# Prefix of a hybrid layer: c products in PSUM banks of their own, the own block's decay from running sums by DMA

## Chip, cores, metric

The kernel runs on the 8 cores of one Trainium2 chip, each core working on its own block of 128 tokens. The time is that of the slowest core in microseconds. Engines: PE (TensorE), DVE (VectorE), ACT (ScalarE), POOL (GpSimd), SP (SyncE, here only an issuer of DMAs).

## What is computed

One layer on x (1024 tokens, width 1024): RMS norm and input projection, sliding-window attention and a Mamba-2 branch side by side, their projections gated and added, then an expert retrieval and a gated embedding. The change touches the Mamba-2 branch:

```
xbc = silu(causal_conv(xbc, conv_w) + conv_b)             # 4 taps
dt  = softplus(dt_raw + dt_bias);  A = -exp(a_log)
a   = cumsum(dt * A) within a chunk
decay_in = exp(where(causal, a[t] - a[s], -inf))
y_diag = ((C B^T) * decay_in) @ (x * dt)                  # within the chunk
states = B^T @ (x * dt * exp(a_end - a));  y_off = (C @ prev) * exp(a)
```

Each core takes its own 128 tokens as one chunk (the own block) and the seven blocks before it as the source of its state.

## The kernel before

The program has three stages, prefix, mix and peer, written as one instruction list for each engine in `prefix_stage`, `mix_stage` and `peer_stage`; the order on each engine is written out by hand, and engines wait for each other on counted semaphores. The prefix runs over 24 conv tiles of 128 channels in the order `TILES`: b0 b1 b2 c0 c1 b3 c2 c3, then x0 to x15 (tile 8 is x0, `X_AT`). b and x tiles are products over all 1024 tokens, with weights and input split in a high and a low part: 48 matmuls of 512 columns (L356). c tiles need the last 131 tokens only: 8 products in plain float32 (L452, 16 passes in the trace). Products alternate between two pairs of PSUM banks by the parity of the tile number (`bank`), and `multiply(n)` waits until tile n-2 is evacuated, c tile or not.

DVE evacuates tile n with the scale of the norm (L724), convolves it with four operations (L739, L744) and makes the low part of later weights (`split`, L690). `EVACUATE_NEXT` has it evacuate c0 in the middle of the convolution of b2, and c2 in the middle of that of b3. ACT applies silu (L614, L618, L620) and makes the high part of weights (L580). PE then turns each b and x tile by eight transposes into the bank pair `turn` (L469); ACT copies turned b tiles out (`keep_b`, L626), DVE the x tiles (`scale_x`, L806). `TURN_B` says behind which tile a b tile is turned.

Step sizes: PE's dt products (L441) lie in the banks `small` and `sums`; DVE copies them as rows (L754), PE turns them with L475 into `small`, DVE adds the bias (`ask_exps`), ACT makes exponentials and a logarithm (`dt_exps`, `dt_log`), POOL does the softplus and running sums of later blocks (L331 to L350) and sets `steps_ready`. Behind x0, `sum_steps` (L483 to L485) sums over the tokens and ACT makes exponentials of it (`decays`).

Decay within the own block, for each of four groups of eight heads: DVE multiplies the 0/1 mask `upto` by the steps (`spread_steps`, L788, 128 x 1024), PE multiplies the mask `later` by it in two products of 512 columns into `small` (`segments`, L505), ACT takes the exponential of each (`segment_decays`, L653), DVE multiplies by C B^T (`weigh_decay`, L795). `segments` runs in PE's order behind the first two x tiles of a group, the first of all behind x0. `sum_tile` (L518, L522) reads the decays. Behind the prefix, the weights of the mix stage stream in from the moment that x15's first pass is done (`rest_used`).

## Time and profile before

| what | value |
|---|---|
| time, median of 3 runs | 925.2 us (924.59 to 926.55) |
| profiled execution | 925.9 us |
| its span, slowest core (all cores 916.0 to 924.4) | 924.4 us |
| PE busy | 782.3 us, 85% of the span |
| DVE, ACT, POOL busy | 569.7, 297.8, 175.0 us |
| chain that ended last | PE 52%, DMA 22%, DVE 11%, issue 7%, ACT 5% |

Busy time of an engine is not its share of the end: the chain of work is what tells which wait counted. The prefix ends at some 344 us of the span, the mix stage at about 480, the rest is the expert stage, bound by gathers. All windows, timelines and chains below are of core 0, the slowest.

### The profile page before, as it was taken

To read this page: it belongs to the slowest core of one execution; us is meant where nothing else is said; L and a number is where in the kernel's file an instruction comes from. 1 tells how busy PE (TensorE), PEld (TensorE's weight loads), DVE (VectorE), ACT (ScalarE), POOL (GpSimd) and SP (SyncE) were. 2 spreads that over 40 slices of the span, in tenths; PEclk is the share of its full clock that TensorE was granted. 3 is DMA by queue.
4 is the path that set the end of the run, shared out by engine and by line. 5 is a ranking of instruction groups with operands and counts; after the bars stand their busy time and mean duration, and the time that the engine had idled before them with its cause. 6 is when DMAs were issued, how large, how long until landed. Compare 5 with 4: busy or idle time off the path is not lost.

```text
span 924.4 us, 10181 instructions; the slowest of 8 cores (916.0 to 924.4 us)
## 1 busy us (share of the span) xinstructions
PE 782.3 (85%) x3092; PEld 513.5 (56%) x3092; DVE 569.7 (62%) x1016; ACT 297.8 (32%) x517; POOL 175.0 (19%) x171
## 2 busy tenths in 40 slices
PE   8999999999999999999982767786778777677687
PEld 6677788888888866666872324342433324223235
DVE  6485766666576546769856664565556565575454
ACT  7244422232222217768631120131212121122423
POOL 0405100000000000000003323333343233334250
PEclk9999999999999999999997779799888879978699
DMA  8602201011000298997999999999999999999991
GB/s 248 174 23 92 92 23 46 24 46 45 25 23 1 69 295 269 331 321 244 323 330 338 319 333 336 336 339 341 335 338 335 340 330 333 336 327 306 340 355 60
DMA packets 31094, 210.81 MB, mean 228 GB/s; under 512 B 4448, under 2 KB 6064, under 8 KB 11456
## 3 DMA queue, kind: packets, MB, share of 16 engines
q0 software_dynamic: 19488, 135.93, 43.7%
q1 hardware_dynamic: 11408, 74.23, 24.4%
q8 instruction: 26, 0.43, 0.2%
q14 instruction: 28, 0.23, 0.1%
q10 hardware_dynamic: 144, 0.00, 0.0%
HBM read 209.59 MB, written 0.55 MB: 227 GB/s over the span
## 4 chain that ended last, share of the span: by engine, by line
PE 52%; DMA 22%; DVE 11%; issue 7%; ACT 5%; POOL 2%; DVEq 0%; ACTq 0%; SPq 0%; POOLq 0%
DMA peer_rows<-in_peer_uv,peer_expert 21%; PE prefix_odd_banks L356 11%; PE peer_expert_acc L1748 11%; PE banks L356 11%; PE prefix_sums L518 3%; DVE peer_rows L1958 3%; PE banks L1069 2%; PE prefix_turn L469 2%; PE banks L1088 2%; PE banks L1089 2%; PE banks L1090 2%; PE banks L387 2%; POOL peer_rows L1642 1%; DVE prefix_conv L744 1%; DVE split_input L1445 1%
## 5 line engine op out<-in xcount | busy, mean ns | idle before, releaser
L1748 PE MATMUL peer_expert_acc<-peer_rows,peer_diagonal 128*128 128x512 f32 x508 | 271.2, 695 | 119.5 <-ACT peer_diagonal L1828 119.4
L1642 POOL DMA_INDIRECT peer_rows<-in_peer_uv,peer_expert x126 | 144.0, 1143 | 647.7 <-DVE peer_expert L1898 389.1
L1748 PEld LDWEIGHTS peer_expert_acc<-peer_rows,peer_diagonal 128*128 128x128 f32 x508 | 110.9, 225 | 272.5 <-issue 272.4
L1958 DVE SCALAR_TENSOR_TENSOR peer_rows<-peer_rows,peer_h 128x1024 f32<-128x1024 f32 x128 | 155.0, 1224 | 124.6 <-DMA peer_rows<-in_peer_uv,peer_expert 122.3
L1823 ACT ACTIVATE peer_hidden<-peer_hidden 128x4 f32<-128x4 f32 (+1 forms) x41 | 8.4, 205 | 300.8 <-DVE peer_rows L1958 300.8
L356 PE MATMUL banks<-split_input,prefix_w_hi 128*128 128x512 f32 x320 | 90.6, 403 | 3.4 <-DVE split_input L697 1.6
L356 PE MATMUL prefix_odd_banks<-split_input,prefix_w_hi 128*128 128x512 f32 x320 | 91.6, 408 | 0.0
L744 DVE SCALAR_TENSOR_TENSOR prefix_conv<-prefix_padded,prefix_taps,prefix_conv 128x1024 f32<-128x1024 f32 x60 | 77.1, 1285 | 6.4 <-DVE prefix_padded_c L724 0.4
L356 PEld LDWEIGHTS banks<-split_input,prefix_w_hi 128*128 128x128 f32 x320 | 59.5, 188 | 20.3 <-issue 6.9
L356 PEld LDWEIGHTS prefix_odd_banks<-split_input,prefix_w_hi 128*128 128x128 f32 x320 | 60.5, 190 | 17.6 <-issue 3.9
L356 PE MATMUL banks<-split_input,prefix_w_lo 128*128 128x512 f32 x160 | 50.8, 398 | 0.0
L356 PE MATMUL prefix_odd_banks<-split_input,prefix_w_lo 128*128 128x512 f32 x160 | 50.5, 396 | 0.0
L1828 ACT ACTIVATE peer_diagonal<-const_identity,peer_active 128x128 f32<-128x128 f32 x127 | 41.6, 391 | 18.5 <-DVE peer_active L1964 18.0
L580 ACT ACTIVATE prefix_w_hi<-prefix_w_raw 128x1024 fp32r<-128x1024 f32 x20 | 21.1, 1056 | 72.0 <-PE prefix_odd_banks L356 37.4
L1445 DVE TENSOR_TENSOR split_input<-stream,mix_high 128x2048 fp32r<-128x2048 f32 x16 | 36.1, 2286 | 3.4 <-ACT mix_high L1282 3.4
L1069 PE MATMUL banks<-stream,halo_h 128*128 128x512 f32 x80 | 35.7, 595 | 0.0
L356 PEld LDWEIGHTS banks<-split_input,prefix_w_lo 128*128 128x128 f32 x160 | 30.3, 190 | 7.4
L356 PEld LDWEIGHTS prefix_odd_banks<-split_input,prefix_w_lo 128*128 128x128 f32 x160 | 30.3, 190 | 7.4
L1282 ACT ACTIVATE mix_high<-stream 128x2048 fp32r<-128x2048 f32 x16 | 29.8, 1911 | 11.6 <-PE banks L1090 11.6
L724 DVE TENSOR_TENSOR prefix_padded<-prefix_odd_banks,prefix_rstd 128x1024 f32<-128x1024 f32 x10 | 12.2, 1223 | 33.9 <-PE prefix_odd_banks L356 33.7
L618 ACT ACTIVATE prefix_conv<-prefix_conv 128x1024 f32<-128x1024 f32 x16 | 17.0, 1061 | 45.6 <-DVE prefix_conv L744 45.5
L724 DVE TENSOR_TENSOR prefix_padded<-banks,prefix_rstd 128x1024 f32<-128x1024 f32 x10 | 12.2, 1225 | 26.5 <-PE banks L356 24.2
(357 smaller groups left out, 1080.3 us busy)
## 6 DMA issues: line engine op xcount, KB each, us to landing
stream<-in_w_stream SPq DMA_DIRECT2D x25, 2048.0 KB, 12.8
prefix_w_raw<-in_w_xbc SPq DMA_DIRECT2D x24, 512.0 KB, 3.5
prefix_staging<-in_x_t SPq DMA_DIRECT2D x8, 512.0 KB, 6.4
peer_rows<-in_peer_uv,peer_expert POOLq DMA_INDIRECT x126, 11.1
halo_h<-in_x_t SPq DMA_DIRECT2D x1, 1024.0 KB, 8.2
bias<-scratch_rel_row POOLq DMA_DIRECT2D x1, 1024.0 KB, 7.9
experts_keys<-in_peer_keys SPq DMA_DIRECT2D x1, 1024.0 KB, 13.2
halo_h<-in_w_ple SPq DMA_DIRECT2D x1, 1024.0 KB, 10.4
```

Of the source, the lines that this page charges most:

```text
L356: mm = pe.matmul(bank(n)[:, half * HALF:(half + 1) * HALF], w[:, order(n) % 2, k * P:(k + 1) * P], h[:, k, half * HALF:(half + 1) * HALF], ...
L518: pe.matmul(sums[:, slot, :], b_nat[:, c, g, :], x_scaled[:, j % 2, c, :], start=(c == 0), stop=(c == OWN - 1))
L580: act.activation(w_hi[:, order(n) % 2, :], w_raw[:, n % RAW, :], ACT.Copy).then_inc(high, 1)
L724: link(dve.tensor_tensor(place, bank(n)[:, 0:cols], rstd[:, T - cols:], ALU.mult))
L744: ins = dve.scalar_tensor_tensor(out=out, in0=source[:, k:k + count], scalar=tap[:, k:k + 1], in1=out, op0=ALU.mult, op1=ALU.add)
L1069: mm = pe.matmul(banks[:, o % 2, :], halo_h[:, k, P:], stream.columns(c, k), start=(k == 0), stop=(k == KD - 1))
L1282: act.activation(high_part(c, half), stream.place(c)[:, HALVES[half], :], ACT.Copy).then_inc(high_made, 1)
L1445: dve.tensor_tensor(stream.rest(c)[:, half, :], stream.place(c)[:, half, :], high_part(c, i).bitcast(F32), ALU.subtract).then_inc(rest_mad ...
L1642: pool.indirect_dma_start(rows[:, slot % RING, :], None, a["peer_uv"], bass.IndirectOffsetOnAxis(ap=expert[:, slot:slot + 1], axis=0)).the ...
L1748: mm = pe.matmul(expert_acc[:, half, :], diagonal[:, slot % DIAGONALS, :], rows[:, slot % RING, D + half * HALF:D + (half + 1) * HALF], st ...
L1828: act.activation(diagonal[:, slot % DIAGONALS, :], const.identity, ACT.Copy, scale=active[:, slot:slot + 1]).then_inc(diagonal_made, 1)
L1958: dve.scalar_tensor_tensor(out=u, in0=u, scalar=1.0, in1=h[:], op0=ALU.mult, op1=ALU.mult, accum_out=hidden[:, slot:slot + 1]).then_inc(do ...
```

## The change

It has two parts. First, c tiles get banks of their own: c0 and c2 in `sums`, c1 and c3 in `small`; b and x tiles alternate by their order among themselves and wait for the tile two before in that order. `EVACUATE_NEXT` is gone; DVE evacuates tiles strictly in turn. Tile b1 is turned behind c0, not behind b0. `ask_exps` runs directly behind the evacuation of b2, `dt_exps` ahead of the first `keep_b`, and `dt_log` behind silu of b2.

Second, the eight `segments` products go. `sum_steps` gets one product more, the running sums of the own block with heads as rows. ACT copies it to `sum_rows`, POOL stores it to a scratch in DRAM and loads it back, one group of eight heads at a time, to all 128 partitions (`later_sums`, two buffers of 512 KB). DVE takes the minimum with each token's own sum (`own_sum`), ACT the exponential of it less the own sum, head by head with `neg_own` as bias: eight operations of 128 x 128 for a group, all behind the second x tile of the group.

```diff
-EVACUATE_NEXT = {2: 2, 5: 1}
-TURN_B = {2: (0, 1), 5: (2,), X_AT: (5,)}
+TURN_B = {2: 0, 3: 1, 5: 2, X_AT: 5}
...
         def bank(n):
-            return flat((odd_banks if n % 2 else banks)[:, :, :])
+            if not is_c(n):
+                return flat((odd_banks if order(n) % 2 else banks)[:, :, :])
+            return small[:, 0:C_COLS] if TILES[n][1] % 2 else flat(sums[:, :, :])[:, 0:C_COLS]
...
+            pool.wait_ge(row_ready, 3)
+            pool.dma_start(sums_dram, sum_rows).then_inc(row_stored, 16)
+            pool.wait_ge(row_stored, 32)
+            for g in range(GROUPS):
+                if g >= 2:
+                    pool.wait_ge(segments_read, 2 * (g - 1))
+                heads = sums_dram[HEADS_PER_GROUP * g:HEADS_PER_GROUP * (g + 1), :].rearrange("h t -> (h t)")
+                pool.dma_start(flat(later_sums[:, g % 2, :, :]), heads.partition_broadcast(P)).then_inc(sums_in[g % 2], 16)
...
             def multiply(n):
-                pe.wait_ge(evacuated, n - 1)
                 if is_c(n):
+                    g = TILES[n][1]
+                    if g < 2:
+                        pe.wait_ge((dt_rows_ready, dt_asked)[g], 1)
+                    else:
+                        pe.wait_ge(evacuated, TILES.index(("c", g - 2)) + 1)
...
+                pe.wait_ge(evacuated, SPLIT[order(n) - 2] + 1)
                 pe.wait_ge(low, order(n) + 1)
...
             def sum_steps():
+                pe.wait_ge(evacuated, X_AT)
...
+                pe.matmul(small[0:SSM_HEADS, HALF // 2:HALF // 2 + P], step[:, OWN, :], const.upto,
                           start=True, stop=True).then_inc(steps_summed, 1)
...
-            def segments(g, r):
-                n = 2 * g + r
-                pe.wait_ge(steps_spread, g + 1)
...
-                pe.matmul(small[:, :], const.later, steps_in[:, 4 * r:4 * r + 4, :].rearrange("p a b -> p (a b)"),
-                          start=True, stop=True).then_inc(segments_made, 1)
...
             def decays():
                 act.wait_ge(steps_summed, 1)
+                own = small[:, OWN * SSM_HEADS:BLOCKS * SSM_HEADS]
+                act.activation(sum_rows, small[0:SSM_HEADS, HALF // 2:HALF // 2 + P], ACT.Copy).then_inc(row_ready, 1)
+                act.activation(own_sum, own, ACT.Copy)
+                act.activation(neg_own, own, ACT.Copy, scale=-1.0)
...
+            def segment_decays(g):
+                act.wait_ge(steps_spread, g + 1)
...
+                for h in range(HEADS_PER_GROUP):
+                    head = HEADS_PER_GROUP * g + h
+                    ins = act.activation(decay[:, g % 2, h, :], later_sums[:, g % 2, h, :], ACT.Exp, bias=neg_own[:, head:head + 1])
+                    if h % 4 == 3:
+                        ins.then_inc(segments_read, 1)
...
             def spread_steps(g):
+                dve.wait_ge(sums_in[g % 2], 16 * (g // 2 + 1))
+                part = later_sums[:, g % 2, :, :]
+                heads = own_sum[:, HEADS_PER_GROUP * g:HEADS_PER_GROUP * (g + 1)]
+                dve.tensor_tensor(part, part, heads.unsqueeze(2).to_broadcast([P, HEADS_PER_GROUP, P]), ALU.min
+                                  ).then_inc(steps_spread, 1)
```

The first `spread_steps` stands in DVE's order behind `mask_cb` of tile 8 and ahead of the evacuation of tile 9; it stood behind the convolution of tile 7 before.

## Rows read from the trace of the kernel before

**Rows 1.** Windows of 50 us: busy time by engine, clock, DMA
```profile
core 0: us, PE busy (x) PEld busy (x) DVE busy (x) ACT busy (x) POOL busy (x), PEclk, DMA share, GB/s
50.00:100.00 50.00, 45.89 (x237) 38.55 (x236) 35.09 (x46) 19.46 (x27) 15.00 (x20) 0.93 0.20 64
150.00:200.00 50.00, 50.00 (x253) 40.97 (x253) 33.01 (x34) 13.85 (x16) 0.00 (x0) 1.00 0.10 32
```

**Rows 2.** Timeline of PE, 62 to 75 us: start, us, operation, [idle before <-releaser]
```profile
62.82 1.94 PE L475 MATMUL prefix_small<-prefix_fold,prefix_square 64*128 64x32 f32 x16 [0.28 <-DVE prefix_square L755]
64.69 1.81 PE L469 MATMUL prefix_turn<-const_identity,prefix_conv 128*128 128x128 f32 x8
67.66 1.94 PE L469 MATMUL prefix_turn<-const_identity,prefix_conv 128*128 128x128 f32 x8 [1.16 <-ACT prefix_b_nat L626]
69.39 3.10 PE L452 MATMUL prefix_odd_banks<-halo_h,prefix_w_raw 128*128 128x131 f32 x16
72.33 1.95 PE L452 MATMUL banks<-halo_h,prefix_w_raw 128*128 128x131 f32 x16
74.03 1.19 PE L356 MATMUL prefix_odd_banks<-split_input,prefix_w_hi 128*128 128x512 f32 x4
```

**Rows 3.** Windows of 2 us, columns as in rows 1
```profile
66.00:68.00 2.00, 0.84 (x5) 0.47 (x4) 1.55 (x2) 0.92 (x1) 0.00 (x0) 0.50 0.00 0
70.00:72.00 2.00, 2.00 (x13) 2.00 (x12) 0.00 (x0) 0.62 (x1) 0.00 (x0) 0.57 0.00 0
```

**Rows 4.** Timeline of PE, 86 to 109 us
```profile
90.01 2.02 PE L452 MATMUL prefix_odd_banks<-halo_h,prefix_w_raw 128*128 128x131 f32 x16 [1.86 <-DVEq L725]
92.84 1.17 PE L356 MATMUL banks<-split_input,prefix_w_hi 128*128 128x512 f32 x4 [0.81 <-DVEq L725]
...
108.14 1.10 PE L505 MATMUL prefix_small<-prefix_square,const_later 128*128 128x512 f32 x2 [1.12 <-ACT prefix_grown L643]
```

**Rows 5.** Chain of work in order of time; last, one row of PE's timeline
```profile
150.28 11.24 PE banks L356 x48
...
164.35 0.91 PE prefix_small L505 x2
...
135.62 0.56 PE L522 MATMUL prefix_sums<-prefix_staging 128*128 128x64 f32 x4
```

**Rows 6.** Timeline of DVE, 120 to 145 us
```profile
120.53 1.22 DVE L724 TENSOR_TENSOR prefix_padded<-prefix_odd_banks,prefix_rstd 128x1024 f32<-128x1024 f32 x1 [7.03 <-PE prefix_odd_banks L356]
...
122.94 4.06 DVE L744 SCALAR_TENSOR_TENSOR prefix_conv<-prefix_padded,prefix_taps,prefix_conv 128x1024 f32<-128x1024 f32 x3
...
131.45 0.69 DVE L795 TENSOR_TENSOR prefix_staging<-prefix_staging,prefix_causal_cb 128x512 f32<-128x512 f32 x1 [1.12 <-ACT prefix_staging L653]
...
142.91 1.22 DVE L788 TENSOR_TENSOR prefix_square<-const_upto,prefix_step 128x1024 f32<-128x1024 f32 x1
```

**Rows 7.** Timeline of ACT, 46 to 115 us
```profile
46.82 3.30 ACT L606 ACTIVATE halo_h<-halo_h,prefix_gain 128x256 f32<-128x256 f32 x8
...
75.93 1.28 ACT L631 ACT_TABLE_LOAD   x1
77.23 0.42 ACT L631 ACTIVATE prefix_work<-prefix_work 128x256 f32<-128x256 f32 x1
...
114.60 0.60 ACT L653 ACTIVATE prefix_staging<-prefix_small 128x512 f32<-128x512 f32 x1
```

**Rows 8.** Timeline of POOL, 35 to 96 us
```profile
35.28 1.21 POOL L323 DMA_DIRECT2D bias<-scratch_rel_row  x1 [1.85 <-DMA scratch_rel_row<-prefix_c_own]
...
77.83 0.87 POOL L331 TENSOR_SCALAR prefix_work<-prefix_work 128x256 f32<-128x256 f32 x1 [32.54 <-ACT prefix_rate L633]
...
91.73 4.16 POOL L350 TENSOR_TENSOR prefix_after<-prefix_after,prefix_step 128x32 f32<-128x32 f32 x6
```

**Rows 9.** DMA issues: queue, kind, count, KB each, median us to landing
```profile
bias<-scratch_rel_row POOLq DMA_DIRECT2D x1, 1024.0 KB, 7.9
...
experts_gain_row<-in_ffn_gain_row SPq DMA_DIRECT2D x1, 512.0 KB, 13.9
```

More of the change, by code:

```diff
@@ L236, in prefix_stage @@
         weight = sb("weight", [P, BLOCKS, SSM_HEADS])
-        grown = sb("grown", [P, SSM_HEADS])
+        grown, own_sum, neg_own = (sb(what, [P, SSM_HEADS]) for what in ("grown", "own_sum", "neg_own"))
+        sum_rows = sb("sum_rows", [SSM_HEADS, P])
         odd_banks = ps("odd_banks", [P, 2, HALF])
@@ L246, in prefix_stage @@
         a_in = [sem(f"a_in{b}") for b in range(DEPTH)]
+        sums_in = [sem(f"sums_in{b}") for b in two]
         (gain_in, small_in, wdt_in, taps_in, high, low, product, evacuated, convolved, silued, turned, b_kept, skipped,
@@ L484, in sum_steps @@
                 pe.matmul(small[:, 0:earlier], const.ones, flat(after[:]), start=False, stop=True)
-                pe.matmul(small[:, earlier:earlier + SSM_HEADS], const.upto, step[:, OWN, :],
+                pe.matmul(small[:, earlier:earlier + SSM_HEADS], const.upto, step[:, OWN, :], start=True, stop=True)
+                pe.matmul(small[0:SSM_HEADS, HALF // 2:HALF // 2 + P], step[:, OWN, :], const.upto,
                           start=True, stop=True).then_inc(steps_summed, 1)
@@ L727, in convolve @@
             def convolve(n):
[L729 to L730 removed]
+                evacuate(n)
+                if n == 2:
+                    ask_exps()
                 if n >= 3:
@@ L2070, in build_layer @@
         states_added, product, x_t_kept = (program.semaphore(what) for what in ("states_added", "mix_product", "x_t_kept"))
-        prefix = prefix_stage(nc, program, a, const, stream, banks, halo_h, rstd_col, y, bias, rel_row, product, states_added)
+        prefix = prefix_stage(nc, program, a, const, stream, banks, halo_h, rstd_col, y, bias, rel_row, sums, product, states_added)
         experts, x_t = ExpertInputs(nc, ctx, halo_h), sb("x_t", [P, KD, P])
```

64 lines of the change are left out of this document (20 added, 44 removed).

## The prediction, made before the changed kernel ran

> **What bounds the kernel now.** First the windows by stage [rows 1]. In 50 to 100 us TensorE (PE) is busy 45.89 of 50 us, in 150 to 200 us all 50.00, while VectorE (DVE) and ScalarE (ACT) have 33 and 14 us of work there. So in the prefix a microsecond of PE work removed, or of PE idleness closed, is a microsecond of time, as long as nobody else becomes late. Later stages hang on the prefix by semaphores alone (the weight stream starts when the last conv tile's first pass is through, the expert gathers when the routing is known), and no clock time holds them; I carry a shift of the prefix's end through to the end at full size.
>
> Then PE's timeline between 62 and 75 us [rows 2]. After the products of step sizes (L475) and the first turned B tile, PE sits idle 1.16 us until ACT has copied that tile out of PSUM; the second turned tile and c0 follow at half speed: eight transposes take 1.73 us from start to start, c0's sixteen matmuls 2.94, the next c tile's sixteen 1.70. The granted clock [rows 3] is 0.50 (1.2 GHz) all through 66 to 68 us, when PE worked 0.84 of 2 us, and 0.57 at 70 to 72; that is full speed (2.4 GHz) from 71.7 on. Third, PE between 86 and 109 us [rows 4]: c3 waits 1.86 us and x0 0.81 us for the evacuation of the c tile two places back, and the first segment product 1.12 us for the decays' exponentials. Fourth, the steady part [rows 5]: each segment product stands in a chain of back-to-back PE work with 0.91 us.
>
> **The change part by part, on PE.**
> The eight segment products go: 8 x 0.91 = 7.3 us [rows 5] (the first took 1.10 [rows 4]).
> The wait of the first one for the exponentials goes with it: 1.12 us; x1's matmuls wait for nothing of that sort (the weights' low part and b3's evacuation are older).
> c tiles in banks of their own: c3 now waits for c1's evacuation, done some 10 us earlier, and x0 for b2's. Idle time of 1.86 + 0.81 = 2.7 us goes.
> Turned tile 1 moves behind c0, so that ACT's copy of tile 0 lies under c0. The idle 1.16 us goes if the copy is ready. ACT now does the step sizes' exponential first. DVE asks for it directly behind b2's evacuation: PE's L475 ends at 64.76, two DVE operations of 1.0 us together end at 65.9, ACT's table load 1.28 and exponential 0.42 [rows 7] end at 67.7, the rates' at 67.9, and the copy (0.92) at 68.8. PE has turn 0 to 66.5 and c0 to 69.0 (clock back) or 69.4 (not back). It is just covered; without the cover each late microsecond would count.
> The clock: with the idle gap closed, PE is busy from 62.8 us on. My estimate is that full speed returns half way through c0, at 68.3 us, between 66 (already low) and 71.7. Then c0 loses 0.5 us of its 2.94 and the turned tile 1 takes 0.87 for 1.73: 1.35 us gained. The lower bound is nothing (the level stays to 71.7), the upper all of c0 at full speed: 1.24 + 0.86 = 2.1.
> Drain: a burst that ends in idleness holds PE longer than its pitch, 1.95 against 1.70 us for c1's sixteen matmuls [rows 2]; four closed gaps give some 4 x 0.2 = 0.7 us.
> Added to PE: one product of 32 by 128 for the running sums by rows. Nearest row: the segment product, two passes of 512 columns in 0.91 us [rows 5]; a quarter of the columns is 0.1 to 0.3; I take 0.2.
> Sum: 7.3 + 1.1 + 2.7 + 1.2 + 1.35 + 0.7 - 0.2 = 14.15, of which some 7.9 us by the end of x1's products (120.4 becomes 112.5) and 0.9 us at each of seven later products. I take 14.1.
>
> **What must stay hidden.** POOL's chain of step sizes begins at 67.8 for 77.83 [rows 8], but its logarithm comes only behind silu of b2 on ACT: convolve(2) is no longer stopped by a c evacuation, ends at 71.1, a table load, silu, copy and a table load later the log is there at 75.5. From there POOL's rest takes some 13 us, as before up to the end of the last additions at 95.9 [rows 8], so it ends at 88.7. PE needs it behind x0 and a turned tile, at 99.4. So this part is worth nothing by itself; it only gives room (without it, 95.9 would just do). POOL and DVE now overlap in other operations; DVE is ready with the weights of x0 at 81, x0 can start at 87.3 (was 92.84).
> The new path: sums by rows at 100.5, ACT's copy behind split(10) and a turned tile 101.0, POOL's store 0.5 and landing 1.85 [rows 8], POOL issues two broadcasts of 512 KB at 103.5 and 104.7. Nearest rows for landing: 7.9 us for 1 MB in small pieces and 13.9 for a broadcast of the same size while the stream ran [rows 9]; the queues are nearly empty at 105, so 4 to 8 us, 108 to 112. DVE waits for it with nothing else to do, for its tile 8 is done at 107.6 and x1's product comes at 112.5 (before it sat idle 7.03 us there [rows 6]). Behind this wait on DVE stand evacuation of x1, its convolution, scale_x and weigh_decay. The minimum over 128 x 1024 costs what the removed multiplication of that shape did, 1.22 us [rows 6].
> ACT: eight exponentials of 128 x 128 with a bias column for two of 128 x 512 (0.60 each) [rows 7]. Eight scaled copies of 128 x 256 took 3.30; with half the columns 1.8 to 2.5 in all. They lie behind one table load instead of two. DVE's weigh_decay behind them ended 5.1 us after the convolution (127.0 and 132.1 [rows 6]) and will to within 0.6 us, since it was the second half, already at that place, that set its end. PE read the decays at 135.6 [rows 5], 8.6 us after the convolution, 7.7 without the product between: 2 us and more in hand. I cost it at nothing; between -0.3 and +1 us for each of four groups if not.
> The later broadcasts (groups 2 and 3) have 40 us. SP's queue is not moved past anything.
>
> One mechanism could hold the broadcast longer: POOL's descriptors might be written only when DVE's work on tile 8 pauses, at 107.6 at the latest; landing would then be at 111.6 to 115.6, which costs PE 0 to 2 us. It is part of the rival of late decays below. The Trainium skill speaks for it: its page SBUF — State Buffer (section SBUF: two separate sides) says that GpSimd can't write the descriptors of its own DMAs while VectorE holds the port that they share. No row here shows such a delay.
>
> **The rivals.**
> Clock late: the half speed stays up to 71.7 although the gap is closed; 1.35 us less, profiled gain 12.8, time 912.4. For it: the level was down at 66.0, when PE had been busy for 3 us and its idle gap was still to come, so the light L475 products count for little. Against: what brought the clock back at 71.7 was just turned tiles and c products.
> Late decays: broadcast held up or exponentials slow. Landing has to come before 111.3 or it pushes x1's evacuation, and before some 113.9 to be felt by PE (2.6 us in hand at sum_tile). Landing in 13.9 us as in [rows 9], 118, would cost 4 us; four groups at 1 us each for ACT would cost about the same: 913 to 918.
> Slower: the same wait, at its worst. DVE's in-order wait for the first broadcast stops all tiles behind it; from a landing at 128 us (24 us after issue) the whole gain of 14 is gone and every further microsecond is lost, 926 to 930. Nothing in the trace lands so late on queues that are this empty.
> More: c0 at full speed at once, and the drains larger, 1.5 us more: 909.5.
> Gain given back later: the weight stream and gathers run at DMA share 1.0 from 350 us on and the slowest core of eight counts; the cores' spans differ by 8 us. A different phase of the clock in the expert stage is worth 1 to 3 us both ways. It widens, with no direction. Within 0.2% (1.9 us) needs 12 us given back, by no mechanism that I see.
>
> **How the numbers follow.** The profiled execution took 925.9 us with a span of 924.4; the runs' median is 925.2. 925.9 - 14.1 = 911.8 for a profiled run, 911.1 against the median. Chances: forecast 0.52, clock late 0.17, late decays 0.14, more 0.11, given back to no change 0.02, slower 0.04. The range reaches from 908 to 917, taking in the clock case, the late decays' better part and most of the larger gain. A measurement of this kernel tells 0.2% from no change. Faster by over 0.2%: 0.94, within 0.02, slower 0.04.
>
> **What would show it.** c3 and x0 start without a wait for DVE; no wait at L469 for ACT; x0's first matmul at 87.3 (86.5 to 88.6); the clock at 1.00 from 68.3; x1's product done at 112.5; then a pitch of 14.1 us in every tile where 15.0 alternated; the first broadcasts landed by 112 and PE in no wait at sum_tile; the keys' products at 312.8 for 326.9. Wrong would be: DVE idle for DMA beyond 112.5, PE idle before L518 or L522, PE idle before the second turned tile, or the expert stage longer than now by more than 2 us.

## The result, and the profile after

The changed kernel took 913.6 us, median of 4 runs (912.71 to 915.94); the kernel before, with one run more, 925.88 (924.59 to 926.8). The ratio is 0.9866, with a 95% interval of 0.9848 to 0.9885: 12.3 us gained where 14.1 were forecast. The profiled execution took 915.94 us. Its page gives the span and PE's busy time (782.3 before), VectorE's (569.7) and ScalarE's (297.8):

```profile
span 914.4 us, 10159 instructions; the slowest of 8 cores (906.0 to 914.4 us)
...
PE 771.9 (84%) x3078; PEld 507.5 (55%) x3078; DVE 570.6 (62%) x1016; ACT 293.0 (32%) x536; POOL 182.5 (20%) x176
```

The slowest core is now core 5; unless another is named, rows of after are its rows. It began the dt products 0.67 us later than core 0 did before (63.49 for 62.82), which is taken off wherever a clock time is compared. First its windows, which answer to [rows 1] and [rows 3]:

```profile
core 5: us, PE busy (x) PEld busy (x) DVE busy (x) ACT busy (x) POOL busy (x), PEclk, DMA share, GB/s
50.00:100.00 50.00, 49.69 (x264) 41.87 (x263) 38.40 (x48) 20.89 (x29) 16.96 (x20) 0.97 0.24 74
150.00:200.00 50.00, 50.00 (x269) 42.01 (x268) 32.11 (x35) 12.93 (x20) 0.53 (x1) 1.00 0.17 51
...
66.00:68.00 2.00, 2.00 (x11) 2.00 (x10) 1.61 (x3) 1.30 (x2) 0.00 (x0) 0.50 0.00 0
68.00:70.00 2.00, 2.00 (x15) 2.00 (x14) 1.90 (x2) 1.32 (x3) 1.18 (x2) 0.69 0.00 0
70.00:72.00 2.00, 2.00 (x21) 2.00 (x19) 1.72 (x3) 0.23 (x1) 1.84 (x2) 1.00 0.48 123
```

PE's idleness in 50 to 100 us has gone from 4.1 us to 0.3. The clock still falls to 1.2 GHz, but a window average of 0.69 puts its return at 69.2 us, 68.6 on the scale of before, where 68.3 was the estimate and 71.7 the time before. On the five cores where the clock fell it came back between 5.4 and 6.0 us behind the start of the dt products (68.2 to 68.8 on that scale). PE's timeline, which answers to [rows 2, 4] and the last of [rows 5] (L493 the dt products, L487 a turned tile, L469 a c tile, L369 a b or x tile, L505 the new running sums, L529 the reader of the decays):

```profile
63.49 1.94 PE L493 MATMUL prefix_small<-prefix_fold,prefix_square 64*128 64x32 f32 x16 [0.31 <-DVE prefix_square L767]
65.36 1.56 PE L487 MATMUL prefix_turn<-const_identity,prefix_conv 128*128 128x128 f32 x8
66.72 3.19 PE L469 MATMUL prefix_sums<-halo_h,prefix_w_raw 128*128 128x131 f32 x16
69.75 1.04 PE L487 MATMUL prefix_turn<-const_identity,prefix_conv 128*128 128x128 f32 x8
...
87.97 1.17 PE L369 MATMUL banks<-split_input,prefix_w_hi 128*128 128x512 f32 x4
...
101.11 0.41 PE L505 MATMUL prefix_small<-const_upto,prefix_step 128*32 128x128 f32 x2
101.45 1.16 PE L512 MATMUL prefix_sums<-prefix_c_own,prefix_b_own 128*128 128x128 f32 x8
...
113.64 1.03 PE L487 MATMUL prefix_turn<-const_identity,prefix_conv 128*128 128x128 f32 x8
...
128.14 0.56 PE L529 MATMUL prefix_sums<-prefix_staging 128*128 128x64 f32 x4
```

The only idle time left here is the 0.31 us ahead of the dt products. x0 begins at 87.97 (87.30 without the offset, as forecast). The new product holds PE for 0.34 us (101.11 to 101.45). The chain of work in the steady part:

```profile
142.77 11.27 PE banks L369 x48
154.91 1.56 PE prefix_sums L525 x14
156.86 11.24 PE prefix_odd_banks L369 x48
...
185.03 0.92 PE prefix_small L539 x2
185.94 11.20 PE prefix_odd_banks L369 x48
...
304.16 10.37 DMA stream<-in_w_stream
```

The pitch is 14.1 us in every tile. Two things stand here that the forecast did not have. A tile behind a two-pass product such as L539 or the old segment product lasts 11.20, behind a scan product 11.27 and 11.24: part of a small product's 0.92 is given back by what follows it. And the chain passes through a DMA: the first product with the streamed weights waits for its first chunk. Core 5 lost 0.28 us so, core 1 most (the list of PE's waits, 300 to 345 us: total, times, longest):

```profile
PE banks L400 <- DMA stream<-in_w_stream: 1.7, 1, 1.7
```

The new path, on POOL, DVE and ACT, answers to [rows 6 to 8]; one fence for each engine's timeline, and one row of the DMA issues for [rows 9]:

```profile
68.58 1.06 POOL L335 TENSOR_SCALAR prefix_work<-prefix_work 128x256 f32<-128x256 f32 x1 [22.00 <-ACT prefix_rate L639]
...
84.69 5.78 POOL L354 TENSOR_TENSOR prefix_after<-prefix_after,prefix_step 128x32 f32<-128x32 f32 x6
...
104.73 1.10 POOL L364 DMA_DIRECT2D prefix_square<-scratch_sums  x2 [1.69 <-DMA scratch_sums<-prefix_sum_rows]
```

```profile
110.11 1.23 DVE L800 TENSOR_TENSOR prefix_square<-prefix_square,prefix_own_sum 128x1024 f32<-128x1024 f32 x1 [1.46 <-DMA prefix_square<-scratch_sums]
113.90 1.23 DVE L737 TENSOR_TENSOR prefix_padded<-prefix_odd_banks,prefix_rstd 128x1024 f32<-128x1024 f32 x1 [2.57 <-PE prefix_odd_banks L369]
...
125.41 0.69 DVE L807 TENSOR_TENSOR prefix_staging<-prefix_staging,prefix_causal_cb 128x512 f32<-128x512 f32 x1 [0.48 <-ACT prefix_staging L665]
```

```profile
68.42 0.90 ACT L632 ACTIVATE prefix_b_nat<-prefix_turn 128x896 f32<-128x896 f32 x1
...
122.85 2.46 ACT L665 ACTIVATE prefix_staging<-prefix_square,prefix_neg_own 128x128 f32<-128x128 f32 x8
```

```profile
prefix_square<-scratch_sums POOLq DMA_DIRECT2D x3, 512.0 KB, 5.3
```

The broadcast lands at 110.0 us (109.4 on the scale of before). DVE waits 1.46 us for it and then still 2.57 for x1's product, so the wait costs nothing. The decays are done at 126.1, 2.0 us before PE reads them at 128.14.

All eight cores do the same prefix. Its length from the dt products' start to the keys' first product, by stage, is the measure that the experiments use; "fell" and "up" tell whether the granted clock fell behind the dt products on that core. Each line is one core's own timeline, us:

| | dt products to b3 | b3 to x0 | x0 to end of x1's products | to the keys' product | sum | wait for the chunk on top |
|---|---|---|---|---|---|---|
| before, core 0 (fell; so on 6 cores of 8) | 11.21 | 18.81 | 27.43 | 206.63 | 264.08 | 0 |
| before, core 4 (up; so on 2) | 8.52 | 19.03 | 27.98 | 206.50 | 262.03 | 0 |
| after, core 0 (fell; so on 5) | 8.83 | 15.66 | 25.66 | 200.57 | 250.72 | 0 |
| after, core 4 (up; so on 3) | 8.58 | 15.63 | 25.66 | 200.58 | 250.45 | 0 |
| after, core 1 (up) | 8.58 | 15.64 | 25.65 | 200.75 | 250.62 | 1.71 |

The two cores of before that are called up lost their clock later: at c3, behind the wait of 1.9 us ahead of it, so that x0 began at half speed. That is the 0.5 us by which their third column is longer. The window of core 4 of before:

```profile
88.00:90.00 2.00, 1.96 (x7) 1.45 (x7) 1.70 (x3) 0.00 (x0) 1.55 (x4) 0.55 0.20 33
```

The mean of the eight cores, waits for the chunk included, went from 263.55 to 251.04 us: 12.5, near the 12.3 of the medians. Behind it, from the keys' product to the expert gathers took 158.0 us on every core before; after, 158.1 to 158.3 on five and 159.6 to 159.7 on three. On two of these, cores 2 and 6, the clock dipped late in the mix stage. The third is core 1: there it fell at 315.2 us, at the end of the 1.71 us for which PE stood for the chunk, so that this wait cost some 3.4 us in all. The late window of core 2, and the one of core 1 behind its wait:

```profile
450.00:460.00 10.00, 8.35 (x31) 6.63 (x32) 5.13 (x4) 3.00 (x4) 0.00 (x0) 0.83 0.99 347
```

```profile
316.00:318.00 2.00, 2.00 (x4) 0.97 (x3) 1.69 (x2) 0.72 (x1) 0.00 (x0) 0.50 0.94 303
```

That is 0.7 us in the mean (158.0 to 158.7). From the gathers to the end the eight cores' mean was 436.5 us before, 438.2 after, and 436.3 in the first experiment, which is the changed kernel again; in the profiles of the other experiments it was 435.7 to 438.5; core 5 of the profiled execution took 441.4 there. So the profiled pair, core 0 before and core 5 after, shows 10.0 us of gain where the medians show 12.3: 12.9 in the prefix, less 0.7 by core 5's later start, 2.0 from the gathers on (439.4 to 441.4) and 0.3 before them.

In many executions of the experiments the cores of one die ran at a lower clock over a long stretch (74 to 233 us on cores 4 and 5 of e3's profile); the times below leave those executions out, and the stage lengths the stages that such a stretch touched.

### The profile page after: what moved, and what is told of

Read it like the earlier page. It is cut to its first block, busy times and chain, and to the rows that moved or that the text cites. A ratio compares the mean times of both kernels' runs of the same rounds, so it can differ in the third digit from the quotient of the medians.

```text
span 914.4 us, 10159 instructions; the slowest of 8 cores (906.0 to 914.4 us)
## 1 busy us (share of the span) xinstructions
PE 771.9 (84%) x3078; PEld 507.5 (55%) x3078; DVE 570.6 (62%) x1016; ACT 293.0 (32%) x536; POOL 182.5 (20%) x176
## 3 DMA queue, kind: packets, MB, share of 16 engines
q0 software_dynamic: 20096, 138.04, 45.5%
## 4 chain that ended last, share of the span: by engine, by line
PE 49%; DMA 28%; DVE 9%; issue 7%; ACT 4%; POOL 2%; DVEq 0%; POOLq 0%; ACTq 0%; SPq 0%
DMA peer_rows<-in_peer_uv,peer_expert 22%; PE prefix_odd_banks L369 12%; PE banks L369 11%; PE peer_expert_acc L1756 8%; DMA stream<-in_w_stream 3%; DVE peer_rows L1966 3%; PE prefix_sums L525 3%; POOL peer_rows L1650 2%; PE banks L1077 2%; PE prefix_turn L487 2%; PE banks L1096 2%; PE banks L1097 2%; PE banks L1098 2%; DMA peer_rows<-in_peer_uv,peer_expert_half 2%; PE banks L400 2%
## 5 line engine op out<-in xcount | busy, mean ns | idle before, releaser
L1756 PEld LDWEIGHTS peer_expert_acc<-peer_rows,peer_diagonal 128*128 128x128 f32 x508 | 109.4, 222 | 275.7 <-issue 275.7
L1650 POOL DMA_INDIRECT peer_rows<-in_peer_uv,peer_expert x126 | 146.8, 1165 | 547.4 <-DVE peer_expert L1906 292.3
L369 PE MATMUL banks<-split_input,prefix_w_hi 128*128 128x512 f32 x320 | 89.9, 402 | 3.4 <-ACT split_input L597 2.2
L369 PE MATMUL prefix_odd_banks<-split_input,prefix_w_hi 128*128 128x512 f32 x320 | 90.3, 404 | 0.0
L369 PEld LDWEIGHTS banks<-split_input,prefix_w_hi 128*128 128x128 f32 x320 | 59.7, 190 | 18.7 <-issue 5.3
L369 PEld LDWEIGHTS prefix_odd_banks<-split_input,prefix_w_hi 128*128 128x128 f32 x320 | 60.2, 190 | 15.8 <-issue 2.0
L369 PE MATMUL banks<-split_input,prefix_w_lo 128*128 128x512 f32 x160 | 50.7, 398 | 0.0
L369 PE MATMUL prefix_odd_banks<-split_input,prefix_w_lo 128*128 128x512 f32 x160 | 50.6, 398 | 0.0
L369 PEld LDWEIGHTS banks<-split_input,prefix_w_lo 128*128 128x128 f32 x160 | 30.3, 190 | 7.4
L369 PEld LDWEIGHTS prefix_odd_banks<-split_input,prefix_w_lo 128*128 128x128 f32 x160 | 30.3, 190 | 7.4
L703 DVE TENSOR_TENSOR prefix_w_lo<-prefix_w_raw,prefix_w_hi 128x1024 fp32r<-128x1024 f32 x20 | 24.9, 1246 | 4.9 <-DVE prefix_conv L756 2.9
```

The lines of the kernel that those rows point to most:

```text
L369: mm = pe.matmul(bank(n)[:, half * HALF:(half + 1) * HALF], w[:, order(n) % 2, k * P:(k + 1) * P], h[:, k, half * HALF:(half + 1) * HALF], ...
L703: dve.tensor_tensor(w_lo[:, order(n) % 2, :], w_raw[:, n % RAW, :], w_hi[:, order(n) % 2, :].bitcast(F32), ALU.subtract).then_inc(low, 1)
L1650: pool.indirect_dma_start(rows[:, slot % RING, :], None, a["peer_uv"], bass.IndirectOffsetOnAxis(ap=expert[:, slot:slot + 1], axis=0)).the ...
L1756: mm = pe.matmul(expert_acc[:, half, :], diagonal[:, slot % DIAGONALS, :], rows[:, slot % RING, D + half * HALF:D + (half + 1) * HALF], st ...
```

## The experiments

**e1: the changed kernel again**, for the spread of whatever lies behind the prefix.

> The changed kernel once more, for a narrower interval and a second profile. From PE's dt products (L475 of before) to the first product with the streamed weights, the mean of the cores was 263.6 us before and 251.0 after: 12.5 us gained in the prefix; behind it the mix stage took 0.6 us and the expert stage 1.7 us longer in that profile. Theory (the prefix's gain carries through, the rest is run-to-run): the second profile has the same prefix gain of 12.5 +- 0.5 and an expert stage within 1 us of before's mean 436.5; time lower by 12.5 us. Rival (a part is given back systematically: weights arrive just in time, gathers fall into another phase): stages behind the prefix are again 1.5 to 2.5 us longer, and the time is lower by 10 to 11 us.

Its times were 912.54, 913.28, 913.32 and 914.79 us, the kernel before beside it 924.51 and 926.71. The prefix mean is 251.08 us (251.04 in the first profile), from gathers to end 436.3. The wait for the chunk was there on four cores: 0.89, 0.68, 1.25 and 0.52 us. So the prefix length repeats to 0.1 us, while the clock behind the dt products does not: this time it stayed up on 5 cores of 8, where it had on 3. The dip in the mix stage was there on 4 of the 6 cores that count. So the small wait and the dip are met again, and the surplus of the expert stage is not.

**e2: the first part alone.** c tiles in their own banks, and the new order; the eight segment products stay. Against the kernel before:

```diff
-EVACUATE_NEXT = {2: 2, 5: 1}
-TURN_B = {2: (0, 1), 5: (2,), X_AT: (5,)}
+TURN_B = {2: 0, 3: 1, 5: 2, X_AT: 5}
...
+            if not is_c(n):
+                return flat((odd_banks if order(n) % 2 else banks)[:, :, :])
+            return small[:, 0:C_COLS] if TILES[n][1] % 2 else flat(sums[:, :, :])[:, 0:C_COLS]
```

> Only the first part: c tiles in banks of their own, new turning order, step sizes sooner; the eight segment products stay. Theory (PE work and idle time add up): x0's matmuls start 5.3 us earlier after the dt products, as in the full change, the wait of the first segment product for the exponentials (1.1 us) stays: prefix 5.2 us shorter, time lower by 5.2. Rival (the parts need each other: c products in small and sums collide with segment products and dt): under 3 us. Rival (the first part hides work that the second needs, so alone it gives more): over 7.

920.58, 921.74 and 923.19 us, some 4 below the kernel before beside it (924.51 and 926.71), where 5.2 were expected. The prefix is 258.4 to 258.6 us where the clock fell (5.5 gained on 264.1) and 258.1 to 258.3 where it stayed up (3.8 gained on 262.0). Up to x0 it is the full change to 0.1 us, behind it the old kernel. The first segment product still waits, on PE's timeline of core 0:

```profile
102.65 1.10 PE L513 MATMUL prefix_small<-prefix_square,const_later 128*128 128x512 f32 x2 [1.11 <-ACT prefix_grown L651]
```

That wait needs the second part to go. POOL's chain, begun earlier here too, does not remove it alone, as the forecast said when it priced the earlier chain at nothing.

**e3: the second part alone.** Sums by DMA, minimum and eight exponentials; banks and order of before. Against the changed kernel:

```diff
-TURN_B = {2: 0, 3: 1, 5: 2, X_AT: 5}
+EVACUATE_NEXT = {2: 2, 5: 1}
+TURN_B = {2: (0, 1), 5: (2,), X_AT: (5,)}
...
-            if not is_c(n):
-                return flat((odd_banks if order(n) % 2 else banks)[:, :, :])
-            return small[:, 0:C_COLS] if TILES[n][1] % 2 else flat(sums[:, :, :])[:, 0:C_COLS]
+            return flat((odd_banks if n % 2 else banks)[:, :, :])
```

> Only the second part: decays from running sums by DMA, no segment products; c tiles in the old banks and order. Theory: 8 x 0.87 to 0.91 us of PE work and the 1.1 us of waiting go, 0.34 us of a new product comes: prefix 7.7 us shorter, time lower by 7.7. Rival (the broadcast's latency needs the earlier step sizes): steps were ready at 95.9 and are needed at 105 in this order, so no; if the first spread of DVE waits more than 3 us for DMA, the gain is under 6.

One time, 920.09 us, 5.5 below the kernel before, where 7.7 were expected; one time tells little, and the prefix is the measure. It is 256.4 to 256.6 us where the clock fell (7.6 gained) and 253.6 to 253.8 where it stayed up (8.3 gained). PE's waits, 50 to 300 us, core 0:

```profile
PE prefix_odd_banks L464 <- DVEq L731: 1.9, 1, 1.9
PE prefix_turn L481 <- ACT prefix_b_nat L625: 1.2, 1, 1.2
PE banks L368 <- DVEq L731: 0.8, 1, 0.8
```

The three waits of [rows 2, 4] are all there, and the fourth, for the exponentials, is gone. The parts add up: 5.5 and 7.6 are 13.1 of the 13.4 that both together give where the clock fell. Where it stayed up, 3.8 and 8.3 are 12.1 for 11.6: the 0.5 us that the fall at c3 cost before is counted in both, since it is seen on none of those cores here.

**e4: tile b1 turned right behind b0 again**, the rest of the change kept.

```diff
-TURN_B = {2: 0, 3: 1, 5: 2, X_AT: 5}
+TURN_B = {2: (0, 1), 5: (2,), X_AT: (5,)}
```

> The full change, but the b1 tile is turned directly behind b0 again, ahead of c0, and copied out behind it. Theory: PE idles until ACT has copied tile b0, and that copy now stands behind the exponential of the step sizes on ACT, so the gap is 66.5 to 69.0, 2.3 us, the granted clock stays at half speed to some 71.7 us as before: x0 starts 2.3 + 0.9 us later than in the full change, time 3.3 us higher than it (some 9 us below before). Rival (the clock comes back by itself, whatever PE does in the gap): only the gap counts, 2.3 us.

No time of it counts. The prefix is 253.9 to 255.0 us on four cores: 3.2 to 4.3 longer than the full change, where 3.3 were expected. PE's timeline of core 1, and its clock while PE stood:

```profile
66.70 1.94 PE L487 MATMUL prefix_turn<-const_identity,prefix_conv 128*128 128x128 f32 x8 [2.84 <-ACT prefix_b_nat L632]
```

```profile
64.00:66.00 2.00, 0.00 (x0) 0.00 (x0) 1.89 (x2) 1.99 (x4) 0.18 (x1) 0.50 0.00 0
```

Without c0 between the two turned tiles the gap is 2.7 to 3.0 us, longer than the 1.16 of before, because ACT's exponentials now stand ahead of the copy. From the dt products to b3 takes 12.0 to 13.0 us, more than before the change (11.2). So moving `dt_exps` forward alone would have cost time; c0 as a cover pays for it. The clock fell on all eight cores, on four of them within the gap and on the other four shortly before it began. It was then low for 6.8 us, as on the cores where it fell in the kernel before and in e3, which have the gap of 1.16 us; in every profile where c0 covers the copy it was low for 3.4 us. That is the case for the closed gap bringing the clock back sooner.

**e5 and e6: the broadcast later.** 8 and 24 writes of 128 x 512 zeros on POOL, ahead of the loads; nothing reads them before they are written anew.

```diff
             pool.wait_ge(row_stored, 32)
+            for _ in range(8):
+                link(pool.memset(from_state[:], 0.0))
```

> The full change with eight idle memsets of 128 x 512 on POOL between the store of the sums and the first broadcast, some 5 us by estimate. Theory (DVE's in-order wait has 2.6 us to spare before x1's product, and PE another 2.1 us before it reads the first decays): with the first spread 5.2 us later, PE waits about 0.5 us at the own block's products of tile 0 and the prefix is 0.5 us longer than the full change's 250.7 on an undisturbed core. Rival (a late spread is paid in full because DVE is in order): 5 us longer, or 2.6 us longer if PE has nothing in hand.

> The same with 24 memsets, some 16 us by estimate, so that the landing comes near 126 us. Theory: each microsecond beyond the 4.7 in hand is paid once: prefix about 11 us longer, that is most of the change's gain. Rival (DVE catches up over the next tiles, as it idles 2 to 5 us in each): under 6 us.

These two and the next two experiments are single executions. The 8 writes took 5.04 us, the 24 took 15.36; counted from the start of the dt products, the loads were issued 4.9 and 15.2 us later than in the changed kernel's profile (core 0: at 108.07 and 118.82 for 102.62, with dt products at 61.97 and 62.40 for 61.41). e5: 915.67 us, prefix 250.5 to 251.9, that is 0 to 1 us longer (0.5 expected). On core 0 DVE waited 6.42 us and had the minimum at 113.56; PE waited once behind x0, at the reader of the decays. e6: 927.03 us, prefix 261.3 to 263.6, some 12 longer (11 expected); the minimum began at 123.33. DVE's timeline and PE's list of waits, first of e5, then of e6, core 0 of each:

```profile
113.56 1.23 DVE L802 TENSOR_TENSOR prefix_square<-prefix_square,prefix_own_sum 128x1024 f32<-128x1024 f32 x1 [6.42 <-DMA prefix_square<-scratch_sums]
```

```profile
PE prefix_sums L531 <- DVE prefix_staging L809: 0.4, 1, 0.4
```

```profile
123.33 1.23 DVE L802 TENSOR_TENSOR prefix_square<-prefix_square,prefix_own_sum 128x1024 f32<-128x1024 f32 x1 [15.76 <-DMA prefix_square<-scratch_sums]
```

```profile
PE prefix_turn L489 <- DVE prefix_skip L823: 9.3, 1, 9.3
```

In e5 two cores lost nothing, with the minimum at 50.5 and 50.8 us behind the start of the dt products, and the one with the latest, at 52.1, lost 1.0. So the limit lies near 51 us (113.9 on the scale of before, as the forecast has it), and the full change, at 45.5 to 46.8, has 4.3 to 5.6 us of slack. In e6 PE stood for 9.0 to 9.7 us, near the delay beyond that limit, paid once (9.8 us on core 0, whose minimum began 60.9 us behind the dt products). The rest of the 12 us is the clock: it fell on all eight cores while PE stood and was still low when PE went on, which cost core 0 about 2.4 us more (by estimate, half of the 4.9 us that PE then worked at half speed). Core 0's window behind its stand:

```profile
136.00:138.00 2.00, 2.00 (x11) 2.00 (x11) 1.78 (x2) 0.80 (x1) 0.53 (x1) 0.50 0.16 27
```

So 15 us of delay undo nearly the whole change. This is the slower rival's mechanism, made on purpose, with its price. One detail of e6 differs from the forecast: PE is stopped not at the reader of the decays but one step earlier, at the next turned tile, whose bank DVE has still to read (`skip`). There DVE's in-order queue carries the delay, not the decays.

**e7: store and broadcasts from ACT's queue** and not from POOL's.

```diff
+                act.wait_ge(gain_in, 32)
+                for g in two:
+                    load_sums(g)
...
+                act.dma_start(flat(later_sums[:, g % 2, :, :]), heads.partition_broadcast(P)).then_inc(sums_in[g % 2], 16)
```

> The full change with store and broadcasts issued from ACT's queue instead of POOL's. The landing of the broadcast took 5.3 us from POOL's issue, with DVE convolving meanwhile. Theory (POOL's descriptors are not held up by DVE): issue to landing stays 4 to 5.5 us, and the prefix is the same to 0.2 us, as DVE waits before x1's product with time to spare. Rival (DVE's work holds POOL's descriptors, as the Trainium skill's page SBUF — State Buffer has it): issue to landing falls by 2 us or more.

917.22 us, prefix 250.5 to 250.9 without the wait for the chunk, as in the full change; its slowest core lost its time behind the gathers (443.0 us from there to the end). The row of the DMA issues:

```profile
prefix_square<-scratch_sums ACTq DMA_DIRECT2D x3, 512.0 KB, 5.2
```

5.2 us from ACT's queue, 5.3 from POOL's, and 1.4 against 1.7 for the store, although DVE was at work on tile 8 from 104.7 to 108.6, while POOL issued. Over the eight cores the first broadcast landed 3.9 to 5.2 us after its issue here and 4.2 to 5.5 in the first profile, in the mean 4.4 and 4.7. If DVE held up POOL's descriptors, then by some tenths of a microsecond and not by the 2 us of the rival. The rule that the prediction takes from the Trainium skill (page SBUF — State Buffer, section SBUF: two separate sides) speaks there of VectorE in a 2-port mode, as in float32 copies within SBUF. Which mode DVE was in is not shown here, and the measurement decides: no delay of any size for its float32 operations of tile 8.

**e8: ACT copies the turned tile b0 ahead of the exponentials.**

```diff
-                if n == 2:
-                    dt_exps()
                 if n in TURN_B:
                     keep_b(TURN_B[n])
+                if n == 2:
+                    dt_exps()
```

> The full change with ACT's copy of the turned tile b0 ahead of the step sizes' exponentials. From the dt products to b3's first matmul the full change takes 8.6 to 8.8 us on every core, also on cores whose clock never falls. Theory (on those cores PE waits 1.3 us for the copy, which stands behind table load and exponentials; with a falling clock the wait is hidden by slow matmuls): 7.3 us where the clock stays up, 8.4 to 8.6 where it falls. Rival (what is left there is the clock alone): 8.6 us unchanged.

915.78 us. This came out of core 4 of the changed kernel, whose clock stayed up: there c0 ends before the copy is made, on PE's timeline:

```profile
65.93 1.95 PE L469 MATMUL prefix_sums<-halo_h,prefix_w_raw 128*128 128x131 f32 x16
69.10 1.06 PE L487 MATMUL prefix_turn<-const_identity,prefix_conv 128*128 128x128 f32 x8 [1.22 <-ACT prefix_b_nat L632]
```

In e8, core 2, the turned tile follows c0 at once:

```profile
64.62 1.95 PE L469 MATMUL prefix_sums<-halo_h,prefix_w_raw 128*128 128x131 f32 x16
66.41 1.04 PE L487 MATMUL prefix_turn<-const_identity,prefix_conv 128*128 128x128 f32 x8
```

From the dt products to b3 takes 7.16 us on the two cores whose clock stayed up (7.3 expected, 8.58 in the full change), and the prefix is 249.05 and 249.21. On the six cores where it fell nothing changed: 8.8 us, where I expected 8.4 to 8.6. There c0 at half speed covers the copy in either order.

**e9: b0 turned ahead of the dt products**, with the copy first as in e8. The turned tile fills the 0.31 us gap ahead of the dt products.

```diff
-                if n == 2:
-                    turn_dt()
                 if n in TURN_B:
                     turn_tile(TURN_B[n])
+                if n == 2:
+                    turn_dt()
```

> The full change, with tile b0 turned ahead of the dt products instead of behind them, and ACT's copy of it ahead of the exponentials. Measured from DVE's evacuation of b2 to x0's first matmul, the full change takes 24.4 us where the clock stays up and 24.7 where it falls. Theory: the 0.3 us wait for the dt rows goes and the copy is long done: 22.9 us where the clock stays up; where it falls (light dt products) 24.0 to 24.4. Rival (the light dt products alone make the clock fall, so they may stand anywhere between): the clock falls on about as many cores as before, 6 of 8 at least.

913.1 us, a single execution. Since the order has changed, its prefix is measured from the evacuation of b2: 22.7 us from there to x0 on all eight cores, where the full change takes 24.4 to 24.7; to the keys' product 249.0 where it takes 250.6 to 251.1. PE's timeline and windows of core 0:

```profile
61.95 1.04 PE L487 MATMUL prefix_turn<-const_identity,prefix_conv 128*128 128x128 f32 x8
62.92 1.97 PE L493 MATMUL prefix_small<-prefix_fold,prefix_square 64*128 64x32 f32 x16
64.82 2.06 PE L469 MATMUL prefix_sums<-halo_h,prefix_w_raw 128*128 128x131 f32 x16
```

```profile
64.00:66.00 2.00, 2.00 (x18) 1.96 (x18) 0.85 (x2) 0.00 (x1) 0.00 (x0) 1.00 0.00 0
66.00:68.00 2.00, 2.00 (x20) 2.00 (x20) 1.73 (x2) 1.82 (x3) 0.00 (x0) 1.00 0.16 16
```

The clock stayed at 2.4 GHz on all eight cores, with the same sixteen narrow products in place. So these alone do not make it fall, which was the rival. Two things changed around them, the idle gap ahead and the turned tile behind, which now stands ahead; which of the two counts is not separated.

**e10: the dt products inside b3**, behind its first input block, where their input has long been ready, and c1 after its third; the exponentials are asked for behind the convolution of b2.

```diff
                     multiply_input(n, k)
+                    if n == 5 and k == 0:
+                        turn_dt()
+                    if n == 5 and k == 2:
+                        multiply(4)
```

> The full change, with the dt products moved behind the first eighth of b3's products, c1's behind three eighths, and the question for exponentials behind the convolution of b2. Theory (the granted clock falls because of the light dt products next to the idle gap; between dense products it stays up): no core shows a fall between b2 and x0, and from b2's evacuation to x0's first matmul it takes 22.9 us on every core, 1.5 to 1.8 less than the full change; time lower than the full change by 1.6. Rival (the dt products make it fall wherever they stand): 24 us or more on half of the cores, as b3's dense products then run at half speed for some microseconds. Second rival: steps come too late (POOL starts 6 us later), PE waits at the sums of steps: no gain at all.

913.27 us, median of 4; ratio to the kernel before 0.9838, interval 0.9823 to 0.9854. The clock stayed up on all cores, 22.7 us from the evacuation of b2 to x0: as e9, 1.7 to 2.0 us shorter than the full change. PE waited nowhere for the later steps, so the second rival falls too. (The kernel before took 926.7 to 928.9 on this chip, so ratios are to be compared, not times.)

**e11: the first chunk of weights alone**, the second asked for when it has landed, against the new wait of the keys' product.

```diff
             for c in range(stream.PLACES):
+                if c == 1:
+                    stream.wait(sp, 0)
```

> The full change, with SP waiting for the first chunk of streamed weights before it asks for the second. In profiles of the full change, three to five of eight cores wait 0.3 to 1.7 us at the keys' products for that chunk. Theory (two chunks share the bandwidth, the first lands about 10 us after its issue and PE needs it after 10.2): the first lands after 6 to 8 us, no core waits, the mean prefix is 0.4 us shorter and nothing later is longer, as PE needs the second chunk 20 us later. Rival (the gap in SP's stream moves all later chunks back by some 5 us, and the streamed weights are what bounds the mix stage): the mix stage is 1 to 5 us longer.

915.96 us; ratio 0.9865 (0.9846 to 0.9883), the full change's. The waits remain, 0.70, 0.99 and 0.94 us on three cores. The list of PE's waits of core 3:

```profile
PE banks L402 <- DMA stream<-in_w_stream: 1.0, 1, 1.0
```

My theory, that the chunk shares the queues with the ones behind it, falls: alone it still took 10.8 to 11.1 us to land on the three cores that waited (305.38 to 316.46 on core 3), and PE wants it 10.2 us after it is asked for. The rival, that the mix stage gets longer by the later chunks, falls too: from the keys' product to the gathers took 158.3 us in the mean. Which cores wait can be read from all the profiles together. Take the cores in neighbours, 0 and 1, 2 and 3, and so on. In 53 of the 56 such pairs of the fourteen profiles the core that asked later waited longer for its chunk (the other three pairs asked within 0.1 us of each other): 9.5 to 11.8 us for 7.8 to 10.8 (each core's times count from its own start). Of the 51 waits of PE, 45 fell on the later of two neighbours, and the six others in pairs that asked within 0.5 us. In the changed kernel's profile core 0 asked at 302.08 and core 1 at 303.21 (one row of the DMA issues of each):

```profile
stream<-in_w_stream SPq DMA_DIRECT2D x1, 2048.0 KB, 8.7
stream<-in_w_stream SPq DMA_DIRECT2D x1, 2048.0 KB, 11.8
```

The plain reading is that the neighbour's earlier request holds the chunk up. It is not shown: no run here holds one of the two back on purpose, and what they share is open.

**e12: e10 and e11 together.**

> The two changes of the last two kernels together, on top of the full change. Theory: they add up, prefix 1.6 + 0.4 us shorter in the mean than the full change, time 2 us below it, that is about 14.3 us below the kernel before. Rival (the slowest core of eight sets the time, and it is slow for reasons in the expert stage): within 0.5 us of the full change.

Ratio 0.9844 (0.9829 to 0.986), its times 912.38, 913.56, 914.07 and 914.4 us; waits for the chunk 0.98, 1.13 and 0.53. It is e10 again: the chunk part adds nothing. The time lies 14.5 us below the kernel before where 14.3 were expected, but not for the reason given. e9, e10 and e12 have the shortest prefixes, 1.6 to 2.0 us below the change's; e10's ratio lies 0.3% below its, with intervals that overlap a little.

## Why the prediction was right, and where it missed

The direction, the main mechanisms and the range held (913.6 in 908 to 917). The gain was 12.3 us, 1.8 less than the 14.1. Two of its own signs of being in the wrong were seen in part: PE stood ahead of the second turned tile on three cores of eight, and the expert stage was 1.7 us longer in the mean and 2.0 on the slowest core. Point by point, on the cores 0, both of which had the clock fall:

| term | predicted, us | measured, us |
|---|---|---|
| second turned tile, clock: 1.16 + 1.35 | 2.5 | 2.38 |
| waits of c3 and x0 | 2.7 | 3.15 |
| first segment product and its wait, less the new product: 0.91 + 1.12 - 0.2 | 1.8 | 1.77 |
| seven later segment products | 6.4 | 6.06 |
| drains | 0.7 | in the rows above |
| sum | 14.1 | 13.36 |

**The waits of c3 and x0** went as forecast, and e2 and e3 show whose they were. Over the 2.67 us of idleness the stretch gained 0.48, which is the drain of two closed gaps, 0.24 each for the 0.2 that I took. At the other two gaps no such gain is to be seen, so the term of the drains should have been 0.5. That x0 began at 87.30 for the forecast 87.3 is luck to this digit: 0.1 us too much at the clock and the gap met 0.1 too little here.

**The segment products** were each worth 0.85 to 0.87 us, not 0.91 (206.50 to 206.63 less 200.57, by seven): the chain shows that the tile behind such a product is 0.05 shorter. The step that failed is the taking of a chain step's length for its worth. With the new product at 0.34 for 0.2 this is some 0.5 us.

**The clock** came back at 68.6 for the estimated 68.3, on the cores where it fell. The 1.35 us came out nearly right (1.22) by luck in its parts: the second turned tile gave the 0.86, but c0 was not 0.5 us shorter, it was 0.1 to 0.3 longer, most of it at half speed; the first turned tile, which the forecast does not count, gave the rest (1.13 and 1.36 us to the next product on cores 0 and 5, 1.81 before). The step that failed is the one before it: that core 0 stands for all. Before, two cores of eight kept their clock behind the dt products and had no 1.35 us to give; they had 0.5 to give at x0, and there the gain was 11.6 us (262.03 to 250.45). I had read the clock of the slowest core alone. The mean over the cores is 0.4 us below what core 0 shows by this.

**The cover of the copy**, "just covered", held where the clock was back late and failed where it never fell: c0 is 1.2 us shorter there and PE stands 1.22 us for ACT. The forecast takes two ends for c0, 69.0 and 69.4, and none for a clock that never fell; e8 gives the wait back. This and the last point are one fact: where the clock stays up behind the dt products, the change gains nothing by the two turned tiles (8.52 before, 8.58 after).

**The first chunk of weights** was the new wait: 1.71, 0.78 and 0.28 us on three cores, 0.35 in the mean. The step that failed is that a shift of the prefix is carried through at full size. The distance was not shortened: from x15's first product to the keys' first is 14.4 us in both kernels (311.18 to 325.61 on core 1 before, 297.70 to 312.13 on core 0 after), so the margin had always been thin; one core waited before, for 0.23 us. Against the thirteen profiles with the change or a part of it (waits on three to five cores in each) there stands one of before, and whether the chunk comes later by the change is not shown. What is shown, under e11, is that the later of two neighbouring cores waits. On core 1 the clock fell behind the longest wait, for another 1.7 us. The same openness holds for the dip in the mix stage (none on 8 cores before; on 1 to 5 in later profiles), 1.6 us on a core, some tenths in the mean: a part of the "given back later" that I had widened the range for without a direction.

**What must stay hidden** stayed hidden: landing at 109.4 us on the scale of before (108 to 112 forecast), no cost of DVE's wait, eight exponentials in 2.46 us (1.8 to 2.5), the decays ready 2.0 us early ("2 us and more"). e5 and e6 confirm the margin and the price beyond it. POOL's chain ended at 89.8 on that scale and not at 88.7, with 9 us of room.

**The rivals.** "Clock late" (912.4) was not what happened, although the time lies nearer to it than to the forecast: 0.7 us are missing in the terms above, 0.9 by the cores whose clock stays up and by the chunk (13.4 on core 0, 12.5 in the mean of eight), and the rest, 0.2 us, is below what the medians can tell (their interval is 1.7 us either way). "Late decays" and "slower" need a broadcast more than 4 us later than it came. "Given back later" to no change did not come: the mean of the eight cores' spans was 920.3 to 920.8 us in the three executions of before that list them and 907.6 to 910.2 in eight of the changed kernel (the first four and e1's four), 11.9 less in the mean, so of the prefix's 12.5 some 0.6 were lost behind it. Whether the expert stage takes part in that stays open, with a single profile of before (436.5 us) against 435.7 to 438.5.

## What to carry to other kernels

Read the clock on every core before a return of the clock is priced: where it fell on six cores of eight, the price is due on six, and a cover measured at half speed is too short at full speed. An instruction's worth in a back-to-back engine is the difference of two pitches, not its own length. And where a broadcast through DRAM replaces work on the bounding engine, find who stands behind the wait in the waiting engine's queue: here 4 to 5.5 us of delay were free, each one beyond was paid in full, and a stand of 9 us took the clock down as well.

## What was not expected of the hardware

Behind sixteen products of 32 columns with 0.3 us of idleness ahead of them the clock fell on some cores and not on others, in the same program: on 5 cores of 8 in one execution and on 3 in another. With a turned tile in place of the idleness (e9), or with full tiles on both sides (e10, e12), it fell on none of 24 cores. With a gap of 2.7 to 3.0 us behind the turned tile that follows (e4) it fell on all eight, on four of them before that gap began.

The first 2 MB chunk of the weight stream took 11.8 us to land on one core (303.21 to 315.01 on core 1 of the changed kernel) and 8.7 on its neighbour, which had asked 1.1 us sooner; keeping the second one back (e11) did not bring it in in time. The later of two neighbouring cores waited longer in 53 pairs of 56.
